# GLA gates in a streaming encoder layer: ScalarE's gate work one step later, the log gates in two steps of their own, and a wait per token tile

## The chip, the cores and the metric

The kernel runs on one core of one Trainium2 chip. The time is that of one execution on the device, in microseconds (us), of its only core. PE is TensorE, PEld its loading of weights, DVE VectorE, ACT ScalarE, POOL GpSimd, SP the engine that issues most of the DMAs. A name such as SPq or ACTq in a row is an engine's sequencer, which issues DMAs and handles semaphores.

## What is computed

One layer of an encoder works on 640 tokens: a prompt of 512, and eight streams of 16 tokens each that bring states along. Its token mixer projects the normed input to 12,840 columns and runs three recurrences beside each other (Mamba-2 SSD, gated linear attention, mLSTM); a gated merge and a feed-forward part follow. The change concerns gated linear attention (GLA) alone:

```python
la = jax.nn.log_sigmoid((glr @ p['gla_w_gate'] + p['gla_b_gate']).astype(f32)) / GLA_TAU
o, gla_new = _gla_scan(q, k, v, la.reshape(bsz, length, GLA_HEADS, GLA_DK), gla0.astype(f32))

def step(s, xs_):                      # of _gla_scan, over blocks of tokens
    qb, kb, vb, lb = xs_
    bc = jnp.cumsum(lb, axis=1)
    decay = jnp.exp(jnp.where(mask, bc[:, :, None] - bc[:, None], -jnp.inf))
    att = jnp.sum(qb[:, :, None] * kb[:, None] * decay, axis=-1)
    o = jnp.einsum('btsh,bshv->bthv', att, vb) + jnp.einsum('bthk,bhkv->bthv', qb * jnp.exp(bc), s)
    ...
```

There are 4 heads with 128 key and 256 value channels, so the log gates `la` are 512 numbers for each token. The log of a sigmoid is computed as min(x, 0) - ln(1 + exp(-|x|)).

## The kernel before

All five engines walk one list, the plan, and each executes its own part of every entry in that order, in program order on its queue; semaphores join them. The plan mixes two kinds of entries. A unit is a block of a projection: 24 matmuls (8 slices of the inner dimension, three products of high and low parts each), either 256 or 320 columns wide, or, for token tiles 1 to 3 of the row-wise projections, 512 columns wide. A wide unit comes as two entries of 12 matmuls, the unit and its "rest". Before the matmuls of a unit, other engines convert weights that a later unit needs: ACT writes the high part (`split_hi`, L388), DVE the low part (`split_lo`, L397). After them ACT and DVE take the result away (ACT's tanh L551 and DVE's product L612 for the columns of the GLA output gate called `gr`; an ACT copy, L549, for the mLSTM's values called `mv`), and ACT issues the store two units later. Results alternate between two banks, so a unit waits until the unit two before it has been taken away.

The other kind of entry is a step of a stage. `spread` deals out the steps of the stage `Gla` evenly over 63 unit entries: after entry n of 63 the steps up to (n+1) x (number of steps) / 63, rounded down, have been placed. Before there are 55 steps, so eight entries have no step behind them. I count units from the start of the list. The stage's units are U75 to U128; U75 to U83 are the last of `gr`, U84 to U115 eight chunks of mLSTM columns (320 wide), U116 to U128 the values `mv`.

The steps are:

- `gate` 0 to 2 (token tiles 0 and 1, 2 and 3, 4). PE computes all five gate products in `gate` 0 (L1913, L1915). DVE adds the bias (L1853), ACT computes Abs (L1723) and Exp (L1725) of the same tiles, in the same step.
- `ln`: ACT computes Ln (L1729) of all five tiles, which takes an activation table other than tanh's; DVE forms all five log gates (L1857, semaphore `la`).
- `tile` 0 to 39: the recurrence over five tiles of 128 tokens, staggered by eight steps. In a tile's first step PE computes the diagonal products (L1951), waits for `la`, then sums the log gates over tokens with a triangular matrix (L1957); ACT copies the sums (L1737), POOL forms differences (L1782 to L1790), ACT their Exp (L1742), DVE multiplies (L1808), PE multiplies block pairs (L1968).
- `mask`, then `stream` 0 to 7: the eight streams' states, in four buffers `s_in`. PE computes an update (L1929) and reads the state (L1934), DVE writes the new state over it (L1900), SP stores it (L1702) and loads the next state into a buffer (L1660) once that buffer's store has landed. In step k, from 1 to 4, SP first waits for the store of buffer k-1, issues load k+3, and then waits for the new state k and stores it; all on one queue. The same memory held Abs and Exp of the gates, so SP issues the first four loads in `tile` 0, after a wait for `la` 5.
- `root` and `norm`: the last tile's normalisation.

In the list before, the entries around the gates are: U76, `gate` 0, U77, `gate` 1, U78, `gate` 2, first half of U79, `ln`, rest of U79, `tile` 0, first half of U80, `tile` 1, rest of U80, first half of U81, `tile` 2, rest of U81, `tile` 3, U82, `tile` 4, U83, `tile` 5, U84. The weights of U79's first half are converted at U77, those of its second half at U78, those of U84 at U82 and U83.

Of the kernel before, what the change touches and what calls it, by code (L numbers as in the profile page):

```python
# [10 lines left out]
ACT = mybir.ActivationFunctionType  # L11
# [7 lines left out]
NT = T // P  # L19
# [919 lines left out]
class Convolution(Stage):  # L939
# [7 lines left out]
    NR = NH + 5  # L947
    STEPS = [("conv", c) for c in range(XBC // P + 2)]

# [614 lines left out]
class Gla(Stage):  # L1564
# [8 lines left out]
    NL = [len(LEVELS)] * NPT + [len([l for l in LEVELS if 2 * l <= DEC_S])]  # L1573
    BEGIN = [i * (len(LEVELS) + 1) for i in range(NT)]
    SB, NI = 4, 2 * GLA_H
    STEPS = ([("gate", k) for k in range(3)] + [("ln", 0)]
             + [("tile", s) for s in range(BEGIN[NT - 1] + NL[NT - 1] + 4)]
             + [("mask", 0)] + [("stream", it) for it in range(NI)] + [("root", 0), ("norm", 0)])

# [129 lines left out]
    def act_squares(self, act, i):  # L1709
# [5 lines left out]
            self.nc.scalar.activation(self.junk[:, h], self.out(h), ACT.Square, accum_out=self.sq[:, 0, h:h + 1])  # L1715
        act.drain().then_inc(E("squared"), 1)

    def act(self, act, step):
        E, nc, kind = self.m.sem, self.nc, step[0]
        if kind == "gate":  # L1720
            for t in self.GATES[step[1]]:
                act.wait_ge(E("gate"), t + 1)
                nc.scalar.activation(self.tmp_la[:, t], self.la[:, t], ACT.Abs)  # L1723
                act.drain()
                nc.scalar.activation(self.tmp_la[:, t], self.tmp_la[:, t], ACT.Exp, scale=-1.0)  # L1725
        elif kind == "ln":
            act.drain()
            for t in range(NT):
                nc.scalar.activation(self.tmp_la[:, t], self.tmp_la[:, t], ACT.Ln, bias=1.0).then_inc(E("ln"), 1)  # L1729
        elif kind == "tile":  # L1730
            for i, t in self.active(step):
                n, f = self.NL[i], self.fb[i]
                if t == 0:
                    act.wait_ge(E("bc_ps"), i + 1)
                    if i >= 2:
                        act.wait_ge(E("factored"), self.fb[i - 1])
                    nc.scalar.activation(self.flat(self.bc[:, i % 2]), self.mx[:, 1, :], ACT.Copy, scale=1.0 / 16  # L1737
                                         ).then_inc(E("bc"), 1)
                if 1 <= t <= n + 2:
                    j = f + t - 1  # L1740
                    act.wait_ge(E("arg"), j + 1)
                    nc.scalar.activation(self.ex[:, j % 2], self.ex[:, j % 2], ACT.Exp).then_inc(E("ex"), 1)  # L1742
                if t == n + 2:
                    w = DEC_S if i == self.LAST else P
                    if i:
                        act.wait_ge(E("state"), i)
                    nc.scalar.activation(self.e_last[:, :, 0:P // w],
                                         self.bc[:, i % 2].rearrange("p h (n w) -> p h n w", w=w)[:, :, :, w - 1],
                                         ACT.Exp).then_inc(E("e_last"), 1)
                if t == n + 3:  # L1750
                    act.wait_ge(E("kt_tr"), i + 1)
                    nc.scalar.activation(self.kt_tm[:], self.mx[:, 1, :], ACT.Copy).then_inc(E("kt_tm"), 1)
                if t == n + 4 and i < self.LAST:
                    self.act_squares(act, i)
        elif kind == "root":
            self.act_squares(act, self.LAST)
# [86 lines left out]
    def dve(self, dve, step):  # L1843
        E, nc, kind, H = self.m.sem, self.nc, step[0], self.H
        if kind == "gate":
            if step[1] == 0:
                nc.vector.memset(self.state[:], 0.0)
                nc.vector.memset(self.power[:], -0.5)
                dve.drain().then_inc(E("init"), 1)
                dve.wait_ge(E("par_in"), 16 * 9)  # L1850
            for t in self.GATES[step[1]]:
                dve.wait_ge(E("gate_ps"), t + 1)
                nc.vector.tensor_tensor(self.la[:, t], self.mx[:, t, :], self.gb[:], ALU.add).then_inc(E("gate"), 1)  # L1853
        elif kind == "ln":
            for t in range(NT):
                dve.wait_ge(E("ln"), t + 1)
                nc.vector.scalar_tensor_tensor(self.la[:, t], self.la[:, t], 0.0, self.tmp_la[:, t], ALU.min,  # L1857
                                               ALU.subtract).then_inc(E("la"), 1)
        elif kind == "tile":
            for i, t in self.active(step):  # L1860
                n = self.NL[i]
                if t == 0:
                    dve.wait_ge(E("diag"), i + 1)
                    if i >= 2:
                        dve.wait_ge(E("o_ps"), i - 1)
                    nc.vector.memset(self.att[:, i % 2], 0.0)
                    dve.drain()
                    nc.vector.copy_predicated(self.att[:, i % 2], over(self.consts("ident").bitcast(mybir.dt.uint32), 1, H),
                                              self.heads(self.mx[:, 0, :])).then_inc(E("diag_read"), 1)
                if 1 <= t <= n + 2:  # L1870
                    self.dve_factor(dve, i, t - 1)
                if 2 <= t <= n + 1:
                    self.dve_mask(dve, i, t - 2)
                if t == n + 4 and i < self.LAST:
                    dve.wait_ge(E("e_last"), i + 1)
                    dve.wait_ge(E("upd"), i + 1)
                    dve.wait_ge(E("o_ps"), i + 1)
                    for h in range(H):
                        last = nc.vector.scalar_tensor_tensor(self.state[:, h, :], self.state[:, h, :],
                                                              self.e_last[:, h, 0:1], self.upd(h), ALU.mult, ALU.add)  # L1880
                    last.then_inc(E("state"), 1)
                if t == n + 5 and i < self.LAST:
                    self.dve_y(dve, i)
        elif kind == "mask":
            dve.wait_ge(E("kt_tm"), NT)
            dve.wait_ge(E("e_last"), NT)
            nc.vector.memset(self.q_b[:], 0.0)
            dve.drain()
            own = lambda ap, a: ap.rearrange("p h (c a t) -> p h c a t", c=4, a=2)[:, :, :, a, :]
            for a in range(2):  # L1890
                for h in range(H):
                    nc.vector.tensor_copy(own(self.q_b[:, a], a)[:, h], own(self.qg[:], a)[:, h])
                nc.vector.tensor_scalar(self.k_b[:, a], self.kt_tm[:], self.consts("parity")[:, a:a + 1], None, ALU.mult)
            dve.drain().then_inc(E("b_masked"), 1)
        elif kind == "stream":
            it = step[1]
            h, a, s_in = it // 2, it % 2, self.s_in[:, it % self.SB]
            dve.wait_ge(E("inter"), it + 1)
            for c in range(4):
                last = nc.vector.scalar_tensor_tensor(s_in[:, c, :], s_in[:, c, :],  # L1900
                                                      self.e_last[:, h, 2 * c + a:2 * c + a + 1],
                                                      self.mx[:, c, 0:self.V], ALU.mult, ALU.add)
            last.then_inc(E("s_new"), 1)
        elif kind == "norm":
            self.dve_y(dve, self.LAST)
# [34 lines left out]
    def pe_tile(self, pe, i, t):  # L1940
        E, nc, n, H = self.m.sem, self.nc, self.NL[i], self.H
        qk, v, ident = self.qk[:, i % 2], self.v[:, i % 2], self.consts("ident")
        if t == 0:
            pe.wait_ge(E("in%d" % (i % 2)), 32 * (i // 2 + 1))
            if i >= 2:
                pe.wait_ge(E("state"), i - 1)
            elif i == 0:
                pe.wait_ge(E("gate"), NT)
            for h in range(H):
                for rows, cols in self.blocks(1):  # L1950
                    last = nc.tensor.matmul(self.heads(self.mx[:, 0, :])[rows, h, cols], qk[:, 1, h, rows], qk[:, 0, h, cols],  # L1951
                                            start=True, stop=True)
            last.then_inc(E("diag"), 1)
            pe.wait_ge(E("la"), NT)
            tri = self.consts("tris" if i == self.LAST else "trip")
            for h in range(H):
                last = nc.tensor.matmul(self.mx[:, 1, h * P:(h + 1) * P], self.la[:, i, h * P:(h + 1) * P], tri,  # L1957
                                        start=True, stop=True)
            last.then_inc(E("bc_ps"), 1)
# [572 lines left out]
class AdaRest(Stage):  # L2532
# [3 lines left out]
    NB = 4  # L2536
    STEPS = [("ada", n) for n in range((ADA_ALL - ADA_FIRST) // QUADS * KT)] + [("cols", 0)]

# [96 lines left out]
class Small(Stage):  # L2635


    STEPS = [("small", 0)]

# [29 lines left out]
class Merge(Stage):  # L2669
# [4 lines left out]
    NB, RING = 3, 4  # L2674
    STEPS = [("rows", i, t) for i in range(3) for t in range(NT)]

# [997 lines left out]
```

## Time and profile before

| | us |
|---|---|
| median of three runs | 1696.53 |
| lowest and highest run | 1695.36, 1697.53 |
| the profiled execution's own time | 1695.48 |
| its span, first to last instruction | 1693.7 |
| PE busy in the span | 1648.1 |

A row of the timeline begins with its start in us from the start of the span and its duration, then engine, line, operation, output and inputs; in brackets stands the idle time of the engine before it and what ended it. Matmuls overlap, so the duration of one is longer than the distance to the next.

### The profile page before, as it was taken

Reading aid. Unit: us, or ns where it says so; the run is one execution under the profiler, and the core shown is the slowest. Engines: PE = TensorE matmul, PEld = TensorE weight load, DVE = VectorE, ACT = ScalarE, POOL = GpSimd, SP = SyncE. Lnnn points to the kernel's source line nnn. Section 1 sums busy time; section 2 is a strip of 40 time slices with the busy share of each in tenths; the row PEclk is TensorE's granted clock in tenths of the full one; section 3 lists DMA queues with packets and bytes.
Section 4 is the critical chain, followed back from the end, with each engine's and each line's share of the span. In section 5 each row is a group of like instructions: output and inputs, shape, how many; then the busy total and the mean of one; then the engine's idle time right before and its main releaser. Section 6 shows DMA issues by size and latency. Waiting matters only on the chain.

```text
span 1693.7 us, 31458 instructions
## 1 busy us (share of the span) xinstructions
PE 1648.1 (97%) x12437; PEld 1503.9 (89%) x12437; DVE 997.0 (59%) x1839; ACT 652.3 (39%) x1326; POOL 87.4 (5%) x160
## 2 busy tenths in 40 slices
PE   5999999999899999999999999999999999999997
PEld 3879888778799987999998999999999999999996
DVE  3756368663555554435434444555667888888886
ACT  5433355533433331424333443232443333433342
POOL 1000000000222220000000000000000000000001
PEclk8999999999999999999999999999999999999999
DMA  9862445676443437835547766445231322323224
GB/s 339 304 242 66 141 151 181 193 224 206 138 161 129 142 129 228 267 120 164 152 153 252 238 203 205 155 131 163 88 112 51 95 80 80 95 82 93 75 75 162
DMA packets 239522, 265.36 MB, mean 157 GB/s; under 512 B 15079, under 2 KB 213303, under 8 KB 237328
## 3 DMA queue, kind: packets, MB, share of 16 engines
q1 hardware_dynamic: 215310, 234.30, 43.4%
q10 hardware_dynamic: 24066, 29.06, 5.0%
q8 instruction: 99, 1.62, 0.4%
q14 instruction: 47, 0.39, 0.1%
HBM read 202.07 MB, written 61.21 MB: 155 GB/s over the span
## 4 chain that ended last, share of the span: by engine, by line
PE 55%; issue 30%; DVE 4%; PEld 3%; DMA 2%; SPq 1%; DVEq 1%; ACT 1%; POOLq 0%; POOL 0%; ACTq 0%; PEldq 0%
PE pj_acc L478 10%; PE pj_acc L480 10%; PE pj_acc L479 10%; PE pj_acc L492 5%; PE pj_acc L493 4%; PE pj_acc L494 4%; DVE pj_lo L397 1%; PEld pj_acc L480 1%; PEld pj_acc L478 1%; PEld pj_acc L479 1%; DMA pj_raw<-in_w_in 1%; PE mx L2503 1%; PE mx L2448 1%; PE mx L2457 1%; PE mx L2729 1%
## 5 line engine op out<-in xcount | busy, mean ns | idle before, releaser
L478 PE MATMUL pj_acc<-pj_act_hi,pj_lo 128*128 128x320 f32 x1176 | 381.1, 324 | 2.7 <-DVE pj_lo L397 1.7
L480 PE MATMUL pj_acc<-pj_act_hi,pj_hi 128*128 128x320 f32 x1176 | 363.3, 309 | 0.0
L479 PE MATMUL pj_acc<-pj_act_lo,pj_hi 128*128 128x320 f32 x1176 | 363.2, 309 | 0.0
L478 PEld LDWEIGHTS pj_acc<-pj_act_hi,pj_lo 128*128 128x128 f32 x1176 | 220.9, 188 | 26.5 <-issue 21.1
L479 PEld LDWEIGHTS pj_acc<-pj_act_lo,pj_hi 128*128 128x128 f32 x1176 | 221.0, 188 | 3.9 <-issue 3.3
L397 DVE TENSOR_TENSOR pj_lo<-pj_raw,pj_hi 128x1024 fp32r<-128x1024 f32 (+1 forms) x136 | 169.2, 1249 | 92.9 <-ACT pj_hi L388 88.6
L480 PEld LDWEIGHTS pj_acc<-pj_act_hi,pj_hi 128*128 128x128 f32 x1176 | 220.8, 188 | 0.0
L492 PE MATMUL pj_acc<-pj_lo,pj_act_hi 128*128 128x256 f32 (+1 forms) x560 | 191.4, 342 | 3.4 <-DVE pj_lo L397 2.5
L493 PE MATMUL pj_acc<-pj_hi,pj_act_lo 128*128 128x256 f32 (+1 forms) x560 | 185.2, 331 | 0.0
L494 PE MATMUL pj_acc<-pj_hi,pj_act_hi 128*128 128x256 f32 (+1 forms) x560 | 184.9, 330 | 0.0
L388 ACT ACTIVATE pj_hi<-pj_raw 128x1024 fp32r<-128x1024 f32 (+1 forms) x136 | 141.4, 1050 | 36.9 <-PE pj_acc L480 30.0
L424 ACT ACTIVATE pj_hi<-pj_raw 128x512 fp32r<-128x512 f32 (+1 forms) x136 | 92.2, 698 | 152.1 <-PE mx L3160 81.2
L492 PEld LDWEIGHTS pj_acc<-pj_lo,pj_act_hi 128*128 128x128 f32 x560 | 106.9, 191 | 22.4 <-issue 9.0
L494 PEld LDWEIGHTS pj_acc<-pj_hi,pj_act_hi 128*128 128x128 f32 x560 | 107.0, 191 | 10.2
L493 PEld LDWEIGHTS pj_acc<-pj_hi,pj_act_lo 128*128 128x128 f32 x560 | 107.1, 191 | 9.4 <-issue 0.5
L431 DVE TENSOR_TENSOR pj_lo<-pj_raw,pj_hi 128x512 fp32r<-128x512 f32 (+1 forms) x136 | 103.6, 774 | 17.2 <-ACT pj_hi L424 12.8
L3093 PE MATMUL mx<-ff_t_hi,pj_lo 128*128 128x320 f32 x304 | 94.0, 309 | 0.3 <-issue 0.3
L3095 PE MATMUL mx<-ff_t_hi,pj_hi 128*128 128x320 f32 x304 | 93.9, 309 | 0.0
L3094 PE MATMUL mx<-ff_t_lo,pj_hi 128*128 128x320 f32 x304 | 93.9, 309 | 0.0
L478 PE MATMUL pj_acc<-mg_yt_hi,pj_lo 128*128 128x320 f32 x256 | 79.5, 310 | 0.0
L479 PE MATMUL pj_acc<-mg_yt_lo,pj_hi 128*128 128x320 f32 x256 | 79.1, 309 | 0.0
L480 PE MATMUL pj_acc<-mg_yt_hi,pj_hi 128*128 128x320 f32 x256 | 79.1, 309 | 0.0
(440 smaller groups left out, 3132.5 us busy)
## 6 DMA issues: line engine op xcount, KB each, us to landing
pj_raw<-in_w_in SPq DMA_DIRECT2D x50, 1024.0 KB, 5.7
ar_w<-in_w_ada SPq DMA_DIRECT2D x16, 1024.0 KB, 7.1
pj_raw<-in_w_ffn_gate SPq DMA_DIRECT2D x22, 512.0 KB, 3.9
pj_raw<-in_w_ffn_up SPq DMA_DIRECT2D x22, 512.0 KB, 5.2
pj_raw<-in_w_ffn_down SPq DMA_DIRECT2D x11, 1024.0 KB, 4.8
hd_w<-in_w_ada SPq DMA_DIRECT2D x16, 512.0 KB, 11.7
pm<-pj_tm_out ACTq DMA_DIRECT2D x30, 256.0 KB, 2.0
pt<-pj_cm_out ACTq DMA_DIRECT2D x48, 160.0 KB, 2.0
```

The costliest lines, as they stand in the source:

```text
L388: self.nc.scalar.activation(hi[:, k, 0:w], raw[:, k, 0:w], ACT.Copy).then_inc(self.hi_done, 1)
L397: self.nc.vector.tensor_tensor(lo[:, k, 0:w], raw[:, k, 0:w], hi[:, k, 0:w].bitcast(F32), ALU.subtract).then_inc(self.lo_done, 1)
L431: self.nc.vector.tensor_tensor(self.block(self.lo, n, q), self.block_source(n, q), self.block(self.hi, n, q).bitcast(F32), ALU.subtract).t ...
L478: nc.tensor.matmul(out, lo[:, k, col], ahi[:, k, tok], start=(k == 0), stop=False)
L479: nc.tensor.matmul(out, hi[:, k, col], alo[:, k, tok], start=False, stop=False)
L480: last = nc.tensor.matmul(out, hi[:, k, col], ahi[:, k, tok], start=False, stop=(k == KT - 1))
L492: nc.tensor.matmul(out, ahi[:, k, tok], lo[:, k], start=(k == 0), stop=False)
L493: nc.tensor.matmul(out, alo[:, k, tok], hi[:, k], start=False, stop=False)
L494: last = nc.tensor.matmul(out, ahi[:, k, tok], hi[:, k], start=False, stop=(k == KT - 1))
L3093: nc.tensor.matmul(out, wlo[:, k], ahi[:, k], start=(k == 0), stop=False)
L3094: nc.tensor.matmul(out, whi[:, k], alo[:, k], start=False, stop=False)
L3095: last = nc.tensor.matmul(out, whi[:, k], ahi[:, k], start=False, stop=(k == 3))
```

## The change

ACT's work on the gates moves one step later: Abs and Exp of the tiles of `gate` k now stand in step `gate` k+1, and those of tile 4 at the head of `ln`. DVE's log gates leave `ln` for two new steps, `la` 0 (tiles 0, 1) and `la` 1 (tiles 2, 3, 4). PE's sums of tile i wait for i+1 log gates in place of all five. The stage has 57 steps now, and `spread` deals them out anew over the same 63 entries.

```diff
-    STEPS = ([("gate", k) for k in range(3)] + [("ln", 0)]
+    STEPS = ([("gate", k) for k in range(3)] + [("ln", 0), ("la", 0), ("la", 1)]
...
+    def act_gate(self, act, tiles):
+        E, nc = self.m.sem, self.nc
+        for t in tiles:
+            act.wait_ge(E("gate"), t + 1)
+            nc.scalar.activation(self.tmp_la[:, t], self.la[:, t], ACT.Abs)
+            act.drain()
+            nc.scalar.activation(self.tmp_la[:, t], self.tmp_la[:, t], ACT.Exp, scale=-1.0)
+
     def act(self, act, step):
         E, nc, kind = self.m.sem, self.nc, step[0]
-        if kind == "gate":
-            for t in self.GATES[step[1]]:
-                act.wait_ge(E("gate"), t + 1)
-                nc.scalar.activation(self.tmp_la[:, t], self.la[:, t], ACT.Abs)
-                act.drain()
-                nc.scalar.activation(self.tmp_la[:, t], self.tmp_la[:, t], ACT.Exp, scale=-1.0)
+        if kind == "gate" and step[1]:
+            self.act_gate(act, self.GATES[step[1] - 1])
         elif kind == "ln":
+            self.act_gate(act, self.GATES[2])
             act.drain()
...
-        elif kind == "ln":
-            for t in range(NT):
+        elif kind == "la":
+            for t in ((0, 1), (2, 3, 4))[step[1]]:
                 dve.wait_ge(E("ln"), t + 1)
...
-            pe.wait_ge(E("la"), NT)
+            pe.wait_ge(E("la"), i + 1)
```

By the rule of `spread`, worked out, the list becomes: U76, `gate` 0, U77, `gate` 1, U78, `gate` 2, first half of U79, `ln`, rest of U79, `la` 0, first half of U80, `la` 1, rest of U80, `tile` 0, first half of U81, `tile` 1, rest of U81, `tile` 2, U82, U83, `tile` 3, U84. Later on, `stream` 0, 1 and 2 stand behind U122, U123 and U124, where they stood behind U121, U122 and U123; `mask`, `stream` 3 to 7, `root` and `norm` keep their entries.

## Rows read from the trace of the kernel before

**Rows 1.** The page's first part: busy time and share of the span, PE.
```profile
PE 1648.1 (97%) x12437; PEld 1503.9 (89%) x12437; DVE 997.0 (59%) x1839; ACT 652.3 (39%) x1326; POOL 87.4 (5%) x160
```

**Rows 2.** PE's waits from 250 to 500 us: who waited for whom, total, times, longest.
```profile
PE mx L1463 <- DVE ss_w L1299: 2.3, 2, 1.8
...
PE pj_acc L478 <- DVE pj_lo L397: 0.7, 1, 0.7
```

**Rows 3.** Windows of PE: length, busy time (count), granted clock, DMA share, GB/s.
```profile
312.00:318.00 6.00, 4.21 (x48) 1.00 0.85 281
427.00:430.00 3.00, 3.00 (x9) 0.50 0.94 290
434.00:437.00 3.00, 3.00 (x12) 0.50 0.81 222
```

**Rows 4.** Timeline of PE, 417 to 445 us.
```profile
417.48 0.28 PE L492 MATMUL pj_acc<-pj_lo,pj_act_hi 128*128 128x256 f32 x1
...
420.78 0.50 PE L492 MATMUL pj_acc<-pj_lo,pj_act_hi 128*128 128x512 f32 x1 [0.25 <-DVE pj_tm_out L612]
...
426.17 0.50 PE L492 MATMUL pj_acc<-pj_lo,pj_act_hi 128*128 128x512 f32 x1 [2.36 <-DVE pj_lo L397]
...
430.70 0.46 PE L1951 MATMUL mx<-gl_qk 128*32 128x32 f32 x32
433.57 1.91 PE L1957 MATMUL mx<-table,gl_la 128*128 128x128 f32 x8 [2.41 <-DVE gl_la L1857]
...
441.65 0.39 PE L492 MATMUL pj_acc<-pj_lo,pj_act_hi 128*128 128x512 f32 x1
...
444.46 0.64 PE L1968 MATMUL mx<-gl_xf 128*32 128x64 f32 x16
```

**Rows 5.** Timeline of ACT, 421 to 435 us.
```profile
421.36 0.63 ACT L1723 ACTIVATE gl_s_in<-gl_la 128x512 f32<-128x512 f32 x1 [1.95 <-DVE gl_la L1853]
...
423.82 1.04 ACT L388 ACTIVATE pj_hi<-pj_raw 128x1024 fp32r<-128x1024 f32 x1
...
428.46 1.28 ACT L1729 ACT_TABLE_LOAD   x1
429.75 2.71 ACT L1729 ACTIVATE gl_s_in<-gl_s_in 128x512 f32<-128x512 f32 x5
432.48 1.28 ACT L551 ACT_TABLE_LOAD   x1
433.78 0.60 ACT L551 ACTIVATE pj_tm_out<-pj_acc 128x512 f32<-128x512 f32 x1
```

**Rows 6.** Timeline of DVE, 424 to 435 us.
```profile
424.89 1.23 DVE L397 TENSOR_TENSOR pj_lo<-pj_raw,pj_hi 128x1024 fp32r<-128x1024 f32 x1 [2.97 <-ACT pj_hi L388]
...
430.42 3.10 DVE L1857 SCALAR_TENSOR_TENSOR gl_la<-gl_la,gl_s_in 128x512 f32<-128x512 f32 x5 [3.37 <-ACT gl_s_in L1729]
434.41 0.69 DVE L612 SCALAR_TENSOR_TENSOR pj_tm_out<-pj_tm_out,pj_acc 128x512 f32<-128x512 f32 x1 [0.89 <-ACT pj_tm_out L551]
```

**Rows 7.** Timeline of PE: U122's first matmul, `stream` 1, `stream` 7's read of the state.
```profile
641.37 0.39 PE L492 MATMUL pj_acc<-pj_lo,pj_act_hi 128*128 128x256 f32 x1
...
644.43 0.71 PE L1929 MATMUL mx<-gl_v,gl_ex 32*128 32x256 f32 x8
...
673.09 0.64 PE L1934 MATMUL mx<-gl_s_in,gl_xf 128*32 128x256 f32 x8
```

**Rows 8.** SP in the stream steps: first store, last load (timeline), and its waits.
```profile
643.19 0.38 SPq L1702 DMA_DIRECT2D out<-gl_s_in  x1
...
667.06 0.37 SPq L1660 DMA_DIRECT2D gl_s_in<-in_state_gla  x1
...
SPq L1660 <- DMA out<-gl_s_in: 17.7, 4, 6.5
```

**Rows 9.** The load issued at 667.06, KB and us to landing; then line L1702's eight stores.
```profile
gl_s_in<-in_state_gla SPq DMA_DIRECT2D x1, 512.0 KB, 4.6
...
DMA to landing us min/median/max: 3.3/5.7/7.0
```

## The prediction, made before the changed kernel ran

> **What bounds the kernel now.** I read the page's busy times first: PE works 1648.1 us of the span of 1693.7 [rows 1], no other engine more than 59% of it beside. So a change is worth what it takes from PE's pauses and from PE's slow stretches, and costs what it adds to them. Second, the waits of PE in the quarter that holds the gates, and its timeline there. In the gate steps PE pauses three times: 0.25 us before U79, because U77's result is still in its bank; 2.36 us before the second half of U79, for the low part of its weights; 2.41 us before the first sum of the log gates, for all five log gates [rows 4]. A fourth pause of 0.7 comes before U84, for its weights [rows 2]. Third, the granted clock: after the pause of 2.36 it is 0.50 (the lower of the two levels, 1.2 GHz), and again after that of 2.41 [rows 3]. So both pauses are paid twice. A pause of 1.8 elsewhere [rows 2] is followed by a clock of 1.00 [rows 3].
>
> Who made the pauses: in each gate step ACT waits for DVE's bias add (1.95 us idle in `gate` 1), then spends 2.46 us on two tiles (421.36 to 423.82), and only then converts the weights, 1.04 us [rows 5]; DVE's low part follows at 424.89 and PE at 426.17 [rows 4, 6]. Later ACT loads a table (1.28), computes five Ln (2.71), loads the old table (1.28), while DVE forms the log gates as Ln delivers them, up to 433.52 [rows 5, 6].
>
> **The change, ACT a step behind.** Up to U76 nothing moves. U77's matmuls end with the first of U78, at 417.5 [rows 4]. ACT no longer waits in `gate` 0, so U77's tanh follows at once, 417.7 to 418.1 (0.4, estimated from the 0.60 of a tanh of twice the width [rows 5]). DVE takes U77 away by about 418.6, long before U79 at 420.53: the 0.25 goes. ACT then does Abs and Exp of tiles 0 and 1, whose sums are ready: 2.46, to 420.55. The conversion of U79's second weights: 1.04, to 421.6; DVE's low part 1.23 [rows 6], to 422.85. PE starts U79 at 420.53, and its first half takes 2.75 (half a wide unit is 12 matmuls, 441.65 to 444.46 less the start of the next group [rows 4]), to 423.3. The weights are 0.4 us early; the 2.36 goes, and with it the stretch at half clock. I price that stretch by the same 12 matmuls at both levels: U79's second half ran from 426.17 to 430.70, 4.5 us [rows 4], against 2.75: 1.75.
>
> **Log gates, new steps and the weaker wait.** After U78's tanh (422.0) ACT does tiles 2 and 3 (2.46, to 424.45), tile 4 (half of that, to 425.7), the table (1.28), Ln (2.71, to 429.8), the table (1.28), the tanh of U79 (0.60, to 431.7) [rows 5]. DVE reaches `la` 0 only after it has taken U79 away (0.69 [rows 6]), at 432.4, and the first log gate takes a fifth of 3.10 and a little [rows 6]: 433.05. PE meanwhile has no reason to stop: three halves from 423.3 at 2.75 (U79's second, U80's two) end at 431.55, the diagonal products take 0.46 [rows 4], to 432.0. So PE waits again, 433.05 - 432.0 = 1.05 us, with all of U80 behind it, which before came after the sums. The weaker wait is worth little: without it PE would wait for the fifth log gate, four times 0.6 or 2.5 us longer. Bounds of the new pause: none, if the chain on ACT runs 1.05 us tighter than its parts now; 2.41, the pause that the same wait shows now. I take 1.05, since each of its parts has a row. That is below the 1.8 after which the clock held, so I leave the clock at 1.00. Then the second slow stretch goes too: from 433.57, where the sums begin, to 441.65, the start of U81, 8.08 us passed [rows 4]; the sums (about 1.1 at full clock, estimated as 1.91 x 0.5 plus a start) and two halves at 2.75 need 6.6, so 1.5.
>
> Here the Trainium skill speaks against the change: TensorE: Matmul & The Clock Gate, section "HAM oscillation — how this bites in real kernels", tells of pauses between bursts after which the array is back at half clock and pays for it in the next burst. [...] ScalarE: Activation LUTs, section "What ACT_TABLE_LOAD costs", puts a switch at 2.66 us, drain included, where 428.46 to 429.75 shows 1.29 [rows 5]; by the page's price two switches would put `la` 0 some 2.7 us later. The trace has the duration, so it is used.
>
> **Behind the gates.** With PE's start of U81 at about 434.2 in place of 441.65, the chain ACT (sums), POOL, ACT (Exp), DVE keeps its distances and has the half slots of U81 in front of it. Before U84, `tile` 4 stood between U82 and U83 and its DVE work ahead of the second weights; in the new list no step stands there. I let the 0.7 go; if it stays, the price is 0.7. The other entries move by at most one unit and no step is alone in a shorter slot than the chain has now, so I cost them at nothing; their cover is PE's own unit of 3 us, and what it costs if that is gone is below. SP's wait for `la` 5 ends 2 us later in the list, and behind it on SP stand only the first four state loads, needed 200 us later, and the weights from U83 on: nothing.
>
> **The stream steps pay.** `stream` 0 to 2 begin one unit later, the rest where they were. SP's chain begins with the store of state 0, at 643.19, and runs through four stores and three loads, each waiting for a store to land, to the load for `stream` 7, issued at 667.06, landing 4.6 later, at 671.66 [rows 8, 9]. PE reads it at 673.09 [rows 7]: 1.43 us to spare. One unit is 641.37 to 644.43, 3.06 us [rows 7]. Moved by 3.06, with all transfers as long as now, the load is 3.06 - 1.43 = 1.6 us late, and PE waits in `stream` 7. That is the new wait; behind it on PE stand the units from U127's second half on, so it counts in full. Below: the stores take 3.3 to 7.0 with a median of 5.7 [rows 9]; with the first at 3.3, three at 5.7, 0.4 between (an issue takes 0.37 [rows 8]) and 4.6 for the load, the chain takes 26.2, lands at 643.19 + 3.06 + 26.2 = 672.5, and nothing waits. Above: four stores of 7.0 give the last rival. I take 1.6, since it rests on the same transfers.
>
> **Sum** against the profiled execution, 1695.48: pauses 0.25 + 2.36 + 2.41 - 1.05 = 3.97; clock 1.75 + 1.5 = 3.25; U84 0.7; together 7.9; streams -1.6; gain 6.3, so 1689.2. The median of the runs stood 1.05 above the profiled execution; the same execution-to-median distance gives **1690.2**.
>
> **Rivals**, as medians.
> - *The transfers close up* and `stream` 7 doesn't wait: gain 7.9, 1688.6. For: the loads have less beside them in a chain that starts later. Against: it takes a first store as short as the shortest of eight [rows 9].
> - *The half clock comes back once*, after the pause at 432 or because the pauses in `stream` 6 and 7 together act like one of 2.4: -1.75, 1692.0; both, 1693.7. For: falls at 2.36 are not far above. Against: 1.8 without a fall [rows 2, 3].
> - *It doesn't do what it says*: the conversion for U79 still stands behind two tiles of Abs and Exp in ACT's queue. If the tanh of U77 or DVE's sums come 0.4 us or more late, the weights are late again; with a pause back at its old size and its slow stretch (2.36 + 1.75), gain 2.2, 1694.3. For: the margin is 0.4. Against: a little late is a little pause, not the old one.
> - *Slower: the chain of stores.* If every store takes 7.0 (the longest of eight) and the last load as well, with 0.4 between, the chain from 643.19 + 3.06 is 4 x 7.0 + 3 x 0.4 + 7.0 = 36.2, landing at 682.5 and 9.4 late. `stream` 5, 6 and 7 would each pause about 3 us, long enough for the half clock each time, 3 x 1.75: 7.9 - 9.4 - 5.3 = -6.8, 1703.3. It decides once the last load is some 8 us late. For: SP's waits for stores are 17.7 us in four already [rows 8]. Against: three transfers of 7.0 in a row are not in the trace. DMA: Bandwidth & Descriptors, section "Latency and other measured facts", lets HBM's latency rise from 0.2 to 2 us under load, which points this way; the row's spread of 3.3 to 7.0 is what I price by.
>
> **How the numbers follow.** Forecast 0.50, transfers close up 0.19, half clock 0.14, not what it says 0.11, slower 0.06. About 0.2% (3.4 us) is what a measurement here can tell from no change. The forecast, the first rival and most of the second gain more than that: 0.81. The rest of the second and the third lie within: 0.13. The last: 0.06. The range reaches from 1687.3 (the first rival without the new pause, and a little of the runs' spread) to 1694.3 (the third); it leaves out the last rival and the ends of the others.
>
> **What would show it.** Right: no pause before U79's second half; one pause of 0.3 to 2 us before the first sum, ended by DVE's log gate; granted clock 1.00 from 400 to 680; U81's first matmul near 434; no pause at U84; a pause at `stream` 7 ended by the state's load. Wrong: PE waiting for L397 near 423; a clock of 0.50 after 432; or a stream pause that grows to 3 us and more. Were the gain half or less with all pauses gone as told, the loss would be later in the list, in a step that now has a shorter slot.

## The result, and the profile after

The changed kernel takes 1688.2 us (median of four runs, 1685.3 to 1690.1), where the kernel before takes 1696.3. The ratio is 0.9947, with a 95% interval of 0.9934 to 0.996: 9.0 us faster (6.8 to 11.2). A second set of four runs gave 1688.1 and a ratio of 0.9955 (0.9938 to 0.9971), 7.6 us. The forecast was 1690.2, a gain of 6.3. The sign was right, and so was the mechanism at the gates; the gain was a fifth to two fifths larger, mostly since the stream steps paid less than was forecast, and a time by the ratio (0.9947 x 1696.3 = 1687.3) lies at the very end of the range that was given, 1687.3 to 1694.3, with half of its interval beyond it.

The profiled execution of the changed kernel was the slowest of its four, 1690.06, and the reason lies ahead of the change, so single profiles are compared from the first gate product on. Up to there nothing was edited. The first two rows are of the kernel before, its first gate product and U77's first matmul; the third is the first gate product of the changed kernel (timeline of PE).

```profile
412.60 1.14 PE L1913 MATMUL mx<-gl_gw,gl_glr 16*128 16x512 f32 x8
...
414.51 0.38 PE L492 MATMUL pj_acc<-pj_lo,pj_act_hi 128*128 128x256 f32 x1
```

```profile
415.77 1.14 PE L1918 MATMUL mx<-gl_gw,gl_glr 16*128 16x512 f32 x8
```

The kernel before ends at 1693.7, that is 1281.1 us later; the changed one at 1688.2, 1272.5 us later. The gain behind the first gate product is 8.6 us in these two, and that number is used below for every run as "the stretch behind the gates". The 3.2 us by which this execution came late to its gates come from the start of the program (the first matmul of the large projection, L478, came 1.9 later) and from one slow stretch in the stage ahead, which the last section takes up.

The page's first part answers [rows 1]: as much PE work in a shorter span. PE's waits from 250 to 500 us answer [rows 2]; of the four pauses at the gates one is left, ended by the log gate, and L397 has left the list.

```profile
PE 1649.0 (98%) x12437; PEld 1504.0 (89%) x12437; DVE 996.8 (59%) x1839; ACT 651.8 (39%) x1326; POOL 87.5 (5%) x160
```

```profile
PE mx L1463 <- DVE ss_w L1299: 2.3, 2, 1.8
...
PE mx L1962 <- DVE gl_la L1862: 0.9, 1, 0.9
```

The timeline of PE answers [rows 4]. The rows are the first matmuls of U77, of U79, of its second half and of U80's first half, then the diagonal products, the sums (L1962 was L1957), and U81's first matmul.

```profile
417.68 0.38 PE L492 MATMUL pj_acc<-pj_lo,pj_act_hi 128*128 128x256 f32 x1
...
423.53 0.40 PE L492 MATMUL pj_acc<-pj_lo,pj_act_hi 128*128 128x512 f32 x1
...
426.28 0.39 PE L492 MATMUL pj_acc<-pj_lo,pj_act_hi 128*128 128x512 f32 x1
...
429.00 0.39 PE L492 MATMUL pj_acc<-pj_lo,pj_act_hi 128*128 128x512 f32 x1
...
434.53 0.46 PE L1956 MATMUL mx<-gl_qk 128*32 128x32 f32 x32
435.92 1.16 PE L1962 MATMUL mx<-table,gl_la 128*128 128x128 f32 x8 [0.93 <-DVE gl_la L1862]
436.83 0.48 PE L492 MATMUL pj_acc<-pj_lo,pj_act_hi 128*128 128x512 f32 x1
```

U79's second half follows its first after 2.75 us, with no bracket; it runs 2.72 us (426.28 to 429.00) where the kernel before took 4.5. From U77's first matmul to U81's the changed kernel needs 19.15 us (417.68 to 436.83). Before, U77 began as here 1.9 us behind the first gate product, at 414.51, and U81 at 441.65: 27.14. So the gates gave 8.0 us. The granted clock in the same stretches, and the one at 318 to 321 in the stage ahead (windows of PE: length, busy time and count, clock, DMA share, GB/s), answers [rows 3]:

```profile
318.00:321.00 3.00, 3.00 (x8) 0.50 0.63 211
426.00:429.00 3.00, 3.00 (x15) 1.00 0.63 163
436.00:439.00 3.00, 3.00 (x18) 1.00 0.23 87
```

ACT and DVE show why, as [rows 5] and [rows 6] did before. ACT now has its two tiles' Abs and Exp (from 421.13) and the weights (423.59) without a wait; the pause that is left is made at the end: table, Ln, table, tanh of U79, then DVE's product (434.57), then the log gates.

```profile
421.13 0.62 ACT L1722 ACTIVATE gl_s_in<-gl_la 128x512 f32<-128x512 f32 x1
...
423.59 1.04 ACT L388 ACTIVATE pj_hi<-pj_raw 128x1024 fp32r<-128x1024 f32 x1
...
432.65 1.28 ACT L551 ACT_TABLE_LOAD   x1
433.94 1.29 ACT L551 ACTIVATE pj_tm_out<-pj_acc 128x512 f32<-128x512 f32 x2
```

```profile
424.67 1.23 DVE L397 TENSOR_TENSOR pj_lo<-pj_raw,pj_hi 128x1024 fp32r<-128x1024 f32 x1 [1.78 <-ACT pj_hi L388]
...
434.57 0.69 DVE L612 SCALAR_TENSOR_TENSOR pj_tm_out<-pj_tm_out,pj_acc 128x512 f32<-128x512 f32 x1 [7.75 <-ACT pj_tm_out L551]
435.18 3.09 DVE L1862 SCALAR_TENSOR_TENSOR gl_la<-gl_la,gl_s_in 128x512 f32<-128x512 f32 x5
```

At the other end of the stage the rows answer [rows 7 to 9]: the store of state 0 and the load for `stream` 7 on SP, that load's time to landing, and PE's `stream` 7.

```profile
640.62 0.39 SPq L1702 DMA_DIRECT2D out<-gl_s_in  x1
...
663.14 0.37 SPq L1660 DMA_DIRECT2D gl_s_in<-in_state_gla  x1
```

```profile
gl_s_in<-in_state_gla SPq DMA_DIRECT2D x1, 512.0 KB, 4.5
```

```profile
667.70 0.64 PE L1939 MATMUL mx<-gl_s_in,gl_xf 128*32 128x256 f32 x8
```

The load lands at about 667.65 and PE reads at 667.70: the slack of 1.4 us is gone, as forecast, but PE does not wait in this execution. The chain from store to landing took 27.0 us, where it had taken 28.5.

### The profile page after: what moved, and what is told of

The parts are those of the page before. It is cut to its first block, busy times and chain, and to the rows that moved or that the text cites. A ratio compares the mean times of both kernels' runs of the same rounds, so it can differ in the third digit from the quotient of the medians.

```text
span 1688.2 us, 31458 instructions
## 1 busy us (share of the span) xinstructions
PE 1649.0 (98%) x12437; PEld 1504.0 (89%) x12437; DVE 996.8 (59%) x1839; ACT 651.8 (39%) x1326; POOL 87.5 (5%) x160
## 4 chain that ended last, share of the span: by engine, by line
PE 56%; issue 30%; DVE 3%; PEld 3%; DMA 2%; SPq 1%; DVEq 1%; ACT 1%; POOLq 0%; POOL 0%; ACTq 0%; PEldq 0%
PE pj_acc L478 10%; PE pj_acc L479 10%; PE pj_acc L480 10%; PE pj_acc L492 5%; PE pj_acc L494 5%; PE pj_acc L493 5%; PEld pj_acc L480 1%; PEld pj_acc L478 1%; PEld pj_acc L479 1%; DMA pj_raw<-in_w_in 1%; PE mx L2508 1%; PE mx L2453 1%; PE mx L2462 1%; DMA hd_w<-in_w_ada 1%; DVE pj_lo L397 1%
## 5 line engine op out<-in xcount | busy, mean ns | idle before, releaser
L478 PE MATMUL pj_acc<-pj_act_hi,pj_lo 128*128 128x320 f32 x1176 | 381.3, 324 | 2.1 <-DVE pj_lo L397 1.0
L478 PEld LDWEIGHTS pj_acc<-pj_act_hi,pj_lo 128*128 128x128 f32 x1176 | 220.8, 188 | 25.8 <-issue 21.1
L397 DVE TENSOR_TENSOR pj_lo<-pj_raw,pj_hi 128x1024 fp32r<-128x1024 f32 (+1 forms) x136 | 169.0, 1248 | 81.7 <-ACT pj_hi L388 77.4
L478 PE MATMUL pj_acc<-mg_yt_hi,pj_lo 128*128 128x320 f32 x256 | 79.5, 310 | 0.0
```

The costliest lines, as they stand in the source:

```text
L397: self.nc.vector.tensor_tensor(lo[:, k, 0:w], raw[:, k, 0:w], hi[:, k, 0:w].bitcast(F32), ALU.subtract).then_inc(self.lo_done, 1)
L478: nc.tensor.matmul(out, lo[:, k, col], ahi[:, k, tok], start=(k == 0), stop=False)
```

## The experiments

Each was profiled, and all were timed but the second profiles of the kernel before and of the two empty steps. "Stretch" is the time from the first gate product to the end of the span in its profile.

| kernel | median, us | ratio to before (interval) | stretch, us |
|---|---|---|---|
| before, two profiles | 1696.3 | | 1281.1, 1281.5 |
| changed, two profiles | 1688.2, 1688.1 | 0.9947, 0.9955 | 1272.5, 1273.2 |
| sums wait for five | 1692.5 | 0.9973 (0.9962 to 0.9983) | 1278.3 |
| ACT in the same step | 1692.4 | 0.9970 (0.9960 to 0.9980) | 1276.3 |
| ACT behind alone | 1693.3 | 0.9978 (0.9968 to 0.9988) | 1277.9 |
| two empty steps, two profiles | 1691.1 | 0.9963 (0.9948 to 0.9977) | 1275.4, 1277.1 |
| streams back | 1688.5 | 0.9957 (0.9942 to 0.9972) | 1272.5 |
| weights behind the store | 1688.3 | 0.9958 (0.9943 to 0.9973) | 1272.6 |
| Ln behind the tanh | 1686.7 | 0.9949 (0.9935 to 0.9964) | 1272.1 |
| Ln behind the tanh, streams back | 1686.1 | 0.9940 (0.9924 to 0.9957) | 1271.4 |

### The weaker wait undone

```diff
-            pe.wait_ge(E("la"), i + 1)
+            pe.wait_ge(E("la"), NT)
```

> The changed kernel with the sums waiting for all five log gates again; nothing else undone. By my account (each pause of PE counts, and a long one brings the half clock): the fifth log gate is done at 438.27 in the changed kernel's profile, the first at 435.87, so the pause before the first sum grows from 0.93 to about 3.3 us, a stretch at half clock follows (1.7), and the time is 4.1 us above the changed kernel, some 4.5 below the kernel before. Rival 1, the clock holds: 2.4 above the changed kernel. Rival 2, the weaker wait is for show, since the work that the wait holds back is hidden: the same time as the changed kernel.

The sums and two windows behind them:

```profile
434.53 2.08 PE L1962 MATMUL mx<-table,gl_la 128*128 128x128 f32 x8 [3.34 <-DVE gl_la L1862]
```

```profile
434.00:437.00 3.00, 2.47 (x10) 0.50 0.46 95
437.00:440.00 3.00, 3.00 (x9) 0.50 1.03 343
```

The pause is 3.34 us, as told, and the half clock comes, for twice as long as behind the pauses of the kernel before: the windows show 0.50 from 434 to 440. The stretch is 5.8 us above that of the changed kernel: 2.4 of pause, 0.7 of a late load in `stream` 7, and so some 2.7 for the clock. By the runs the kernel is 4.6 us below the kernel before; 4.5 was expected. The weaker wait is not for show, and I had called it worth little.

### ACT's gates back in their own step

```diff
-        if kind == "gate" and step[1]:
-            self.act_gate(act, self.GATES[step[1] - 1])
+        if kind == "gate":
+            self.act_gate(act, self.GATES[step[1]])
         elif kind == "ln":
-            self.act_gate(act, self.GATES[2])
             act.drain()
```

> The changed kernel with ACT's Abs and Exp back in the step of their tiles (tile 4's in gate 2); new steps and weaker wait stay. By my account the pauses of 0.25 and 2.4 us at U79 return with one stretch at half clock (1.75), and there is no pause before the sums, since U80 stands ahead of them and the log gates come no later than in the kernel before: 0.25 + 2.4 + 1.75 - 0.9 = 3.5 us above the changed kernel, about 5 below the kernel before. Rival: the gain came from the new places of the steps alone, and the pause at U79 was hidden behind something else: the same time as the changed kernel.

The pauses of PE from 420 to 445, then the diagonal products and the sums, and a window behind the long pause:

```profile
422.85 0.50 PE L492 MATMUL pj_acc<-pj_lo,pj_act_hi 128*128 128x512 f32 x1 [0.25 <-DVE pj_tm_out L612]
...
428.25 0.59 PE L492 MATMUL pj_acc<-pj_lo,pj_act_hi 128*128 128x512 f32 x1 [2.37 <-DVE pj_lo L397]
...
438.24 0.46 PE L1955 MATMUL mx<-gl_qk 128*32 128x32 f32 x32
438.62 1.16 PE L1961 MATMUL mx<-table,gl_la 128*128 128x128 f32 x8
```

```profile
429.00:431.00 2.00, 2.00 (x6) 0.50 0.80 211
```

Both pauses are back to 0.01 us, with the half clock behind the second, and the sums begin without a bracket. The stretch is 3.9 us above the changed kernel's, 3.5 were expected; the runs put it 5.1 below the kernel before. So ACT's order is what made the two pauses at U79.

### ACT a step behind, and nothing else

```diff
-        if kind == "gate":
...
+        if kind == "gate" and step[1]:
+            self.act_gate(act, self.GATES[step[1] - 1])
+        elif kind == "ln":
+            self.act_gate(act, self.GATES[2])
```

> The kernel before with ACT's Abs and Exp a step behind and nothing else changed (55 steps, log gates in the step ln, sums wait for all five). By my account the pauses of 0.25 and 2.4 at U79 go with the first stretch at half clock, but PE then reaches the sums at 426.6 while the fifth log gate comes at 430.5: a pause of 3.9 in place of 2.4, the second stretch at half clock stays, and so does the 0.7 at U84: gain 0.25 + 2.4 + 1.75 - 1.5 = 2.9 us against the kernel before. Rival, this part carries the gain: 8 us below the kernel before. Rival, the log gates are what ends the stage and ACT's order is for nothing: same as before.

PE's pause before the sums and that before U84:

```profile
435.41 2.08 PE L1962 MATMUL mx<-table,gl_la 128*128 128x128 f32 x8 [4.18 <-DVE gl_la L1862]
457.81 0.41 PE L478 MATMUL pj_acc<-pj_act_hi,pj_lo 128*128 128x320 f32 x1 [0.66 <-DVE pj_lo L397]
```

These are the only pauses of PE from 417 to 460. U79's are gone, and most of what they cost has moved to the sums: 4.18 us in place of 2.41 (3.9 was expected). The 0.66 at U84 is untouched. The stretch is 3.2 us below that of the kernel before, the runs say 3.7 (2.0 to 5.4); 2.9 was expected. Alone, this part gives little over a third of the gain, since PE comes earlier to a wait that doesn't end earlier.

### The places of the steps alone

```diff
-    STEPS = ([("gate", k) for k in range(3)] + [("ln", 0)]
+    STEPS = ([("gate", k) for k in range(3)] + [("ln", 0), ("none", 0), ("none", 1)]
```

> The kernel before with two empty steps behind the step ln: the entries of the list stand as in the changed kernel, ACT's gates and the log gates are as before. By my account the pauses of 0.25 and 2.4 at U79 stay with one stretch at half clock; the pause before the sums goes with its stretch, since U80's 5.5 us stand ahead of them, and the 0.7 at U84 goes: gain 2.4 + 1.5 + 0.7 = 4.6 us against the kernel before, the same as the run with ACT in the same step. Rival, the places carry it all: 8 us below the kernel before. Rival, the places are for nothing: same as before.

> The kernel before with two empty steps again, for a second profile. In the first the pause of 2.36 at U79 was followed by a clock of 1.00. If the fall behind such a pause differs from execution to execution, it can show 0.50 here, and then takes 1.7 us more from the first gate product to the end than 1275.4. Rival, it is fixed by the program: 1.00 and 1275.4 again.

PE's pause at U79 and the sums, with a window behind the pause, first profile and then second:

```profile
424.88 0.50 PE L492 MATMUL pj_acc<-pj_lo,pj_act_hi 128*128 128x512 f32 x1 [2.36 <-DVE pj_lo L397]
...
433.70 1.16 PE L1957 MATMUL mx<-table,gl_la 128*128 128x128 f32 x8
```

```profile
425.00:428.00 3.00, 3.00 (x13) 1.00 0.67 182
```

```profile
424.55 0.50 PE L492 MATMUL pj_acc<-pj_lo,pj_act_hi 128*128 128x512 f32 x1 [2.36 <-DVE pj_lo L397]
...
434.99 1.16 PE L1957 MATMUL mx<-table,gl_la 128*128 128x128 f32 x8
```

```profile
426.00:429.00 3.00, 3.00 (x8) 0.51 1.03 343
```

The pause before the sums is gone with U80 ahead of them, and so is that at U84; the two at U79 stay. The stretch is 5.7 and 4.0 us below the kernel before, the runs say 6.3 (3.9 to 8.8); 4.6 was expected. The same pause of 2.36 was followed once by a clock of 1.00 and once by one of 0.51: the fall of the clock is not fixed by the program. From U79's second half to the sums it took 8.8 us without the fall and 10.4 with it, which is 1.6 of the 1.7 us between the two stretches.

### The stream steps in their old places

```diff
     spread(plan, gla, gla.STEPS, slots(u_gr + 5, u_mo - 1))
+    for it in range(3):
+        k = plan.index((gla, ("stream", it)))
+        plan[k - 1], plan[k] = plan[k], plan[k - 1]
```

> The changed kernel with stream 0, 1 and 2 behind U121, U122 and U123 again, as in the kernel before. The load for stream 7 landed 0.05 us before its use in the changed kernel's profile, and 0.6 to 0.7 late in two of the experiments. By my account the chain of stores and loads begins 3.06 us earlier here, so the load lands at least 1.4 before its use, PE doesn't wait in stream 7, and from the first gate product to the end it takes 1272.5 us, as the changed kernel's profile, or up to 0.7 less than another execution of the changed kernel. Rival, the chain's length doesn't follow its start (the load lands as late as now): a wait of up to 0.7 in stream 7 here too.

SP's first store and last load; that load's time; PE's read in `stream` 7:

```profile
634.66 0.39 SPq L1702 DMA_DIRECT2D out<-gl_s_in  x1
...
659.24 0.37 SPq L1660 DMA_DIRECT2D gl_s_in<-in_state_gla  x1
```

```profile
gl_s_in<-in_state_gla SPq DMA_DIRECT2D x1, 512.0 KB, 4.3
```

```profile
664.57 0.64 PE L1939 MATMUL mx<-gl_s_in,gl_xf 128*32 128x256 f32 x8
```

No wait, and a slack of 1.0 us (1.4 was expected). But the chain, 634.66 to 663.56, takes 28.9 us: it is long again, as in the kernel before. Over all profiles the chain takes 28.1 to 28.9 us in the five with the streams in their old places, and 27.0 to 27.9 in the seven with the new ones and the weights where they were. So the chain's length does follow its start: begun some 3 us later against PE's units, it is shorter by about 1 us. The runs don't show what the wait in `stream` 7 costs: 1688.5 here, 1688.2 and 1688.1 for the changed kernel.

### The weights behind the store of state 2

```diff
+    proj.loads[u_mv + 9].append(proj.loads[u_mv + 8].pop())
```

> The changed kernel with one load of 1024 KB of weights (the second of the last projection's chunks, on SP's queue at U124, ahead of the load for stream 5) moved to U125, behind the store of state 2, where it lay in time in the kernel before. Between the first store and the landing of the last state load the kernel before took 28.5 us, the changed kernel 27.0 with that load ahead. If the place of those 1024 KB is what shortened the chain, it is 28.5 again and PE waits 1.4 to 1.7 us in stream 7, the size that I forecast, so the kernel takes about 1274 us from the first gate product to the end. Rival, the transfers vary from run to run by that much: a chain of 27 to 28 and a wait of 0 to 0.7.

SP's first store and last load:

```profile
638.81 0.39 SPq L1702 DMA_DIRECT2D out<-gl_s_in  x1
...
660.43 0.37 SPq L1660 DMA_DIRECT2D gl_s_in<-in_state_gla  x1
```

The load landed 4.4 us later, at 664.8, and PE read at 665.84 without a wait. The chain is 26.0 us, the shortest of all, where I had expected 28.5. My account of the weights as the cause falls. The part of it that is shorter is the store of state 2: the next load was issued 5.3 us behind it (649.33 to 654.62), and 6.4 to 7.0 in the seven other profiles with the new places, where the weights are issued ahead of it. This is one profile.

What the traces offer in its place is ACT's store of a result, 256 KB, which keeps time with PE's units and not with the chain. In the five profiles with the streams in their old places it is issued within 0.4 us of SP's store of state 3, and that store takes 6.4 to 7.4 us; in the eight others it is issued 2.3 to 4.0 ahead, and the store takes 5.1 to 5.7. The next four rows are, for the kernel before, ACT's store and the time to landing of the store that SP issued at 660.08; then the same for the changed kernel, whose nearest store on ACT stands 3 us ahead of SP's store at 657.83.

```profile
660.02 0.39 ACTq L596 DMA_DIRECT2D pm<-pj_tm_out  x1
...
out<-gl_s_in SPq DMA_DIRECT2D x1, 512.0 KB, 7.0
```

```profile
654.58 0.33 ACTq L596 DMA_DIRECT2D pm<-pj_tm_out  x1
...
out<-gl_s_in SPq DMA_DIRECT2D x1, 512.0 KB, 5.3
```

In the run with the streams back the two are 0.3 apart again and the store takes 7.4. All thirteen profiles fit, but no run moved ACT's store alone: this cause is argued, not shown. That the chain is shorter when it starts later is shown, by that run and by the second of the next section (28.1).

### Ln behind the tanh, without and with the streams back

```diff
-[("ln", 0), ("la", 0), ("la", 1)]
+[("hold", 0), ("ln", 0), ("la", 0)]
...
-        elif kind == "ln":
+        elif kind == "hold":
             self.act_gate(act, self.GATES[2])
+        elif kind == "ln":
             act.drain()
...
-            for t in ((0, 1), (2, 3, 4))[step[1]]:
+            for t in range(NT):
```

> The changed kernel with Ln one step later, behind U79's tanh (Abs and Exp of tile 4 stay where they were), and the five log gates in one step, so that the stage has 57 steps as now. The pause of 0.93 before the sums came from the order on DVE: the first log gate stood behind U79's product, which waited for a tanh behind Ln and two table loads. By my account the tanh now comes right after U79's matmuls, Ln 0.5 us later, the first log gate about 16.3 us after the first gate product, 3 us before PE reaches the sums: no pause, and 1 to 1.2 us less from the first gate product to the end (1271.4). Rival, Ln comes later and ends the wait: a pause as long as now or longer, 1272.5 or more.

> Ln behind U79's tanh, the five log gates in one step, and stream 0 to 2 behind U121 to U123 again: both ends in one kernel. By my account no pause before the sums and none in stream 7: 1271.4 to 1271.6 us from the first gate product to the end, 1.0 below the changed kernel's first profile and 1.6 below its second, some 9.5 below the kernel before. Rival: with PE earlier by 1 us at the sums, a later step meets its chain and takes the 1.0 back: 1272.5.

The sums of the first of the two, then its `stream` 7:

```profile
434.35 0.46 PE L1957 MATMUL mx<-gl_qk 128*32 128x32 f32 x32
434.73 1.16 PE L1963 MATMUL mx<-table,gl_la 128*128 128x128 f32 x8
...
667.05 0.64 PE L1940 MATMUL mx<-gl_s_in,gl_xf 128*32 128x256 f32 x8 [0.47 <-DMA gl_s_in<-in_state_gla]
```

The sums follow the diagonal products with no pause, 19.15 us behind the first gate product in place of 20.15: 1.0 us, as told. Half of it was lost in this execution to a late load in `stream` 7. With the streams back as well there is neither pause, as its sums and its `stream` 7 show:

```profile
434.96 1.16 PE L1963 MATMUL mx<-table,gl_la 128*128 128x128 f32 x8
...
666.68 0.64 PE L1940 MATMUL mx<-gl_s_in,gl_xf 128*32 128x256 f32 x8
```

The stretch is 1271.4, 1.1 and 1.8 below the two profiles of the changed kernel. Its ratio to the kernel before, 0.9940 (0.9924 to 0.9957), is the best of all, but it overlaps with the changed kernel's: that it is faster than that rests on the profiles.

### Both kernels again

> The changed kernel as it is, for a second profile. By my account from the first gate product to the end it takes 1272.5 us again, with the one pause of 0.9 before the sums, a granted clock of 1.00 from the gates to the end of the stage, and a wait of 0 to 0.7 in stream 7; the distance to the kernel before is 8 to 9 us. Rival, that the clock held there was luck: a stretch at 0.50 behind the pause of 0.9, and 1.7 us more.

> The kernel before as it is, for a second profile. By my account its pauses are the same to 0.05 us (0.25, 2.36, 2.41, 0.66), and so is the granted clock of 0.50 behind the two long ones: 1281.1 us from the first gate product to the end. Rival, the fall of the clock behind a pause of 2.4 is not certain (none came in the run with two empty steps): one fall less, and 1.7 us less.

The second profile of the changed kernel, sums and `stream` 7:

```profile
432.95 1.16 PE L1962 MATMUL mx<-table,gl_la 128*128 128x128 f32 x8 [0.93 <-DVE gl_la L1862]
...
665.43 0.64 PE L1939 MATMUL mx<-gl_s_in,gl_xf 128*32 128x256 f32 x8 [0.64 <-DMA gl_s_in<-in_state_gla]
```

The pause before the sums is the same; `stream` 7 waits 0.64 this time, and the stretch is 1273.2, 0.7 longer. The second profile of the kernel before has its pauses to 0.02 us and 0.50 behind both long ones (windows 427 to 429 and 434 to 436); its stretch is 1281.5, so the gain behind the gates is 8.3 by the second pair.

## Where the prediction was right, and the step that failed

- **The two pauses at U79 and their slow stretch**: right in mechanism and size; both are gone, and the run with ACT in the same step brings them back.
- **The new pause before the sums**: 1.05 was told, 0.93 came, with the clock at 1.00. The run with Ln behind the tanh confirms what made it: DVE's product behind ACT's tanh. That the clock would hold was concluded from a single pause of 1.8 behind which it held, which is weak ground, as the last section shows; it did hold behind this pause in all four profiles that have it.
- **The sum of the gates was too small.** Forecast were 3.97 us of pauses and 3.25 of clock, 7.2; U77 to U81 gave 8.0. The pauses are 4.1 of it (5.02 less 0.93), so 3.9 is left for the clock and the restart. U79's second half gave 1.8 (4.53 less 2.72), the sums with the two halves behind them 1.6 (8.08 less 6.48, to 442.40 in the changed kernel). The rest, 0.5, I put down to the restart, by spacing and not by a run: a bracket counts from the end of the last matmul, 0.39 us long at a spacing of 0.23, and the first matmul behind a pause is spaced wider, 0.33 (420.78 to 421.11 in the kernel before). So each pause costs some 0.2 us more than its bracket, and there were three, where one is left.
- **The pause at U84**: 0.7 told, 0.66 gone, here and in every kernel with the new places; it stays in the run without them.
- **The streams' price was the step that failed**, by size: 1.6 us stood in the sum, and 0 to 0.75 came. It is 1.6 of the 2.3 us by which the gain behind the gates (8.6) passed the forecast of 6.3; the gates' 0.8 is the rest. The order of events was right: `stream` 0 to 2 later, SP's chain later, its slack of 1.4 used up. But "all transfers as long as now" did not hold. The chain took 27.0 to 27.9 us when it began later (26.0 with the weights moved), not 28.5. Nor was the 28.5 transfers alone: the store of state 1 followed the load ahead of it by 0.88 us (646.58 to 647.46) where the others follow by 0.41, as SP still waited for that state from DVE; in the new places that wait is gone, and the first store takes 4.1 to 4.5 us to the next load in place of 3.4. The chain also began only 2.8 us later against PE's read (29.90 us ahead of it before, 27.08 after), not 3.06. PE waited 0 and 0.64 us in the two profiles of the changed kernel, 0.47 to 0.75 in four others with the same places and not at all in a fifth. What was measured lies between the forecast and the first rival, *the transfers close up*, and nearer to that rival, which had a chance of 0.19. Why the chain closes up is open: ACT's store fits, and is not shown.
- **The weaker wait** I called worth little, 2.5 us, without the clock. Undone, it costs 5.1 of the 5.8 in the stretch, 2.4 of pause and 2.7 of clock, and 4.2 by the medians: the pause of 3.34 brings the half clock, which I had reckoned with everywhere but there. The parts of the change need each other: ACT behind alone gives 3.2 us, the places alone 4.0 to 5.7, and all but the weaker wait 2.8.
- **The range** had its low end at a gain of 9.2, from the first rival and a little spread; the ratio's interval reaches to a gain of 11.2. With the two terms above at their measured sizes (8.0 + 0.66 and 0 to 0.7) the sum is 8.0 to 8.7, and a forecast of 1688.

## What to carry to other kernels

On an in-order engine, work that waits for another engine stands in front of work that doesn't; moving it one entry later, behind the work that feeds the bottleneck, cost nothing here where its own consumer had time. But follow the bottleneck to its next wait: the pause only moves there unless other work is put ahead of that wait, and the wait is cut to what is needed first. And the chain of dependent DMAs had no fixed length here: moved against the traffic of other queues it changed by about 1 us in 28, and by up to 0.9 from profile to profile with its places the same. So price such a chain with a range from several profiles and not from one.

## What the runs showed of the hardware

The fall of TensorE's clock to 0.50 behind a pause came in one execution and not in another of the same program, and oftener behind longer pauses. Over the thirteen profiles of this case: behind the pause of 0.93 before the sums none in four; behind one of 1.8 in the stage ahead (L1463, the same in every kernel) four in thirteen, the changed kernel's first profile among them [its window 318 to 321, above]; behind one of 1.92 in that stage (L1539, in the run with both ends) none, behind one of 2.12 there (ACT behind alone) one; behind those of 2.36 to 2.41 at the gates six of seven; behind 3.34 and 4.18 both, and behind 3.34 twice as long. That the clock held behind the pause of 1.8 in the one profile of the kernel before [rows 2, 3] was thus no proof that it holds there. A stretch at 0.50 cost 1.4 us behind the pause of 1.8 (5.1 in place of 3.7 us to the next group of L1463), 1.6 to 1.8 behind those of 2.4 and 4.18, and 2.7 behind that of 3.34.
